# Retention layer: the transposes of q, k and the gated outputs move from TensorE to VectorE, in blocks of 32

### Which function is being tuned?

```python
def retention_branch(x, w_in, w_out):            # 8 heads; q, k 256 wide, v, gate 512 wide per head
    q, k, v, gate = split(x @ w_in)
    q, k = rotary(q), rotary(k)                   # halves t1, t2: t1*cos - t2*sin, t1*sin + t2*cos
    ...                                           # k scaled; chunks of 128 tokens
    def step(R, inp):
        qc, kc, vc = inp
        inner = einsum('bhqd,bhkd->bhqk', qc, kc) * intra_decay
        o = einsum('bhqk,bhkv->bhqv', inner, vc) + einsum('bhqd,bhdv->bhqv', qc, R) * query_decay
        ...
    o = group_norm_heads(o)                       # per head
    y = o * silu(gate)
    return y @ w_out
```

### What does the change do?

q and k of the pairs other than the first (h = p = 0) are no longer turned by TensorE and copied by ScalarE: VectorE turns each in sixteen instructions, each of which transposes eight 32 x 32 blocks from 32 partitions into 32 partitions (`block_turn`), straight into `r_T`. For these pairs q is rotated and turned in k's job (job 1) and k in the first job of v (job 2); before, both were rotated in job 2. Of the eight gated output sets six (the first head's of every pair, the second head's of pairs with p = 0) are turned by VectorE into `r_yT`, which shares its memory with the rotation's temporaries; ScalarE and VectorE then split them from there (`block_hi`, `block_lo`). The two other sets (second head of p = 1) stay with TensorE.

```diff
--- before.py
+++ after.py
@@ -348,6 +348,29 @@
                 wait(act, lt_turned, B + b + 1)
                 nc.scalar.activation(dst(b)[0], mx[:, b % 4, :].rearrange("p (c s) -> p c s", s=S),
                                      ACT.Copy).then_inc(lt_hi_ready, 1)
+
+        def block_hi(act, B, src, dst):
+            B = lin(B)
+            for b in range(2):
+                wait(act, lt_turned, B + b + 1)
+                nc.scalar.activation(dst(b)[0], src[:, 2 * b:2 * b + 2, :], ACT.Copy).then_inc(lt_hi_ready, 1)
+
+        def block_lo(dve, B, src, dst):
+            B = lin(B)
+            for b in range(2):
+                wait(dve, lt_hi_ready, B + b + 1)
+                hi, lo = dst(b)
+                nc.vector.tensor_tensor(lo, src[:, 2 * b:2 * b + 2, :], hi.bitcast(F32), ALU.subtract) \
+                    .then_inc(lt_lo_ready, 1)
+
+        def block_turn(dst, src, n0, n1):
+
+            for n in range(n0, n1):
+                i, j = n // 4, n % 4
+                d = dst[32 * j:32 * j + 32].rearrange("p k (t i c) -> p t k i c", t=NT, i=4)[:, :, :, i, :]
+                last = nc.vector.transpose(d, src[32 * i:32 * i + 32].rearrange(
+                    "p t (k j c) -> p t k j c", j=4, c=32)[:, :, :, j, :])
+            return last
 
         def turn_lo(dve, B, dst, n):
             B = lin(B)
@@ -655,6 +678,7 @@
         r_D = at(9216, 2, S)
         r_cs = at(12032, 2, NT, P)
         r_tmp = at(12544, 4, NT * 2 * P)
+        r_yT = at(12544, 4, S)
         r_st = small(NT, 6)
         r_mv = small(NT, 2)
         r_rs = small(NT)
@@ -1310,20 +1334,26 @@
                 for kind in range(2):
                     for _ in range(4):
                         yield
-                    for b in range(2 * kind, 2 * kind + 2):
+                    for b in range(2 * kind, 2 * kind + 2) if h == p == 0 else ():
                         wait(act, sg("rqk_turned"), pr * 4 + b + 1)
                         A(r_T[:, 2 * b:2 * b + 2, :], mx[:, b, :].rearrange("p (c s) -> p c s", s=S),
                           ACT.Copy).then_inc(sg("rqk_copied"), 1)
-                for _ in range(19):
-                    yield
-                turn_hi(act, Lin(B_RO, [(8, h), (4, p)]), part(lt_a, p * 8), 2)
+                for _ in range(22):
+                    yield
+                block_hi(act, Lin(B_RO, [(8, h), (4, p)]), r_yT, part(lt_a, p * 8))
                 yield
 
             def ret_turn(J, h, p):
 
-                split_hi(act, J, 4, 6)
-                turn_hi(act, Lin(B_RO + 2, [(8, h), (4, p)]), part(lt_a, p * 8 + 4), 2)
-                split_hi(act, J, 6, 12)
+                B, dst = Lin(B_RO + 2, [(8, h), (4, p)]), part(lt_a, p * 8 + 4)
+                if p == 0:
+                    split_hi(act, J, 4, 10)
+                    block_hi(act, B, r_yT, dst)
+                    split_hi(act, J, 10, 12)
+                else:
+                    split_hi(act, J, 4, 6)
+                    turn_hi(act, B, dst, 2)
+                    split_hi(act, J, 6, 12)
 
             for h in range(2):
                 for p in range(2):
@@ -1926,6 +1956,8 @@
                 for kind in range(2):
                     for _ in range(4):
                         yield
+                    if h or p:
+                        continue
                     wait(pe, sg("rot_ready"), pr * 2 + kind + 1)
                     for b in range(2 * kind, 2 * kind + 2):
                         for c in range(2):
@@ -1961,7 +1993,6 @@
                     for _ in range(5 if hh == 0 else 9):
                         yield
                 wait(pe, sg("r_o_taken"), pr * 2 + 2)
-                turn_y(h, p, 0)
                 yield
 
             def ret_turn(h, p):
@@ -1976,11 +2007,10 @@
                     J = Lin(J_RET + 6 * p, [(16, h)])
                     mix = None
                     for c in range(6):
-                        hook = ret_turn(h, 0) if p == 1 and c == 0 else None
                         first = h == p == c == 0
                         if c == 2:
                             mix = ret_mix(h, p)
-                        multiply(pe, J + c, lt_b, (J + c).c % 2, later_normed if first else hook, mix=mix,
+                        multiply(pe, J + c, lt_b, (J + c).c % 2, later_normed if first else None, mix=mix,
                                  fresh=B_LNG if first else None)
                 for c in range(4 - h):
                     J = Lin(J_RET + 12 + c, [(16, h)])
@@ -2563,31 +2593,57 @@
                 TT(r_nat[:, 4 + hh], r_nat[:, 2 + hh], r_nat[:, 4 + hh], ALU.mult) \
                     .then_inc(sg("r_y_ready"), 1)
 
+            def rotate(h, p, rc, kind):
+                pr = Lin(p, [(2, h)])
+                J = Lin(J_RET + 6 * p, [(16, h)])
+                wait(dve, acc_taken[1 - kind], (J + kind).half() + 1)
+                wait(dve, lt_lo_ready, B_RO + 8 * h + 4 * p)
+                v = r_nat[:, kind].rearrange("p t (h d) -> p t h d", h=2)
+                x1, x2 = v[:, :, :, 0:P], v[:, :, :, P:2 * P]
+                tmp = [r_tmp[:, i, :].rearrange("p (t h d) -> p t h d", t=NT, h=2) for i in range(4)]
+
+                def rope(i):
+                    a = r_cs[:, i]
+                    return bass.AP(tensor=a.tensor, offset=a.offset, ap=[a.ap[0], a.ap[1], [0, 2], a.ap[2]])
+                TT(tmp[0], x1, rope(0), ALU.mult)
+                TT(tmp[1], x2, rope(1), ALU.mult)
+                yield
+                TT(tmp[2], x1, rope(1), ALU.mult)
+                rc.link(TT(tmp[3], x2, rope(0), ALU.mult))
+                yield
+                TT(x1, tmp[0], tmp[1], ALU.subtract)
+                TT(x2, tmp[2], tmp[3], ALU.add).then_inc(sg("rot_ready"), 1)
+                wait(dve, sg("rot_ready"), pr * 2 + kind + 1)
+                yield
+
+            def turn_qk(kind):
+
+                for n in (0, 4, 7, 10, 13):
+                    last = block_turn(r_T[:, 4 * kind:4 * kind + 4, :], r_nat[:, kind], n, n + 4 if n == 0 else n + 3)
+                    if n == 13:
+                        last.then_inc(sg("rqk_copied"), 2)
+                    yield
+
+            def q_mix(h, p, rc):
+
+                yield from rotate(h, p, rc, 0)
+                yield from turn_qk(0)
+
             def ret_mix(h, p, rc):
                 pr = Lin(p, [(2, h)])
                 J = Lin(J_RET + 6 * p, [(16, h)])
 
-                for kind in range(2):
-                    wait(dve, acc_taken[1 - kind], (J + kind).half() + 1)
...
-                for _ in range(5):
-                    yield
+                if h == p == 0:
+                    yield from rotate(h, p, rc, 0)
+                    yield from rotate(h, p, rc, 1)
+                    yield
+                    yield
+                else:
+                    yield from rotate(h, p, rc, 1)
+                    yield from turn_qk(1)
+                yield
+                yield
+                yield
                 wait(dve, sg("r_inner"), pr + 1)
                 wait(dve, sg("r_D_loaded"), pr * 16 + 16)
                 TT(r_in[:, :, 0:S], mx[:, 0:2, 0:S], r_D[:, :, :], ALU.mult)
@@ -2617,19 +2673,34 @@
                     for _ in range(4):
                         yield
                 gate_y(J, pr, 0)
-                yield
-                yield
-                yield
-                turn_lo(dve, Lin(B_RO, [(8, h), (4, p)]), part(lt_a, p * 8), 2)
+                wait(dve, sg("r_y_ready"), pr * 2 + 1)
+                yield
+                for i in range(4):
+                    last = block_turn(r_yT, r_nat[:, 4], 4 * i, 4 * i + 4)
+                    if i == 3:
+                        last.then_inc(lt_turned, 2)
+                    yield
+                block_lo(dve, Lin(B_RO, [(8, h), (4, p)]), r_yT, part(lt_a, p * 8))
                 yield
 
             def ret_turn(J, h, p):
 
                 split_lo(dve, J, 4, 5)
                 gate_y(Lin(J_RET + 6 * p, [(16, h)]), Lin(p, [(2, h)]), 1)
-                split_lo(dve, J, 5, 6)
-                turn_lo(dve, Lin(B_RO + 2, [(8, h), (4, p)]), part(lt_a, p * 8 + 4), 2)
-                split_lo(dve, J, 6, 12)
+                B, dst = Lin(B_RO + 2, [(8, h), (4, p)]), part(lt_a, p * 8 + 4)
+                if p == 0:
+                    wait(dve, sg("r_y_ready"), Lin(2 * p + 2, [(4, h)]))
+                    for r in range(4):
+                        split_lo(dve, J, 5 + r, 6 + r)
+                        turned = block_turn(r_yT, r_nat[:, 5], 4 * r, 4 * r + 4)
+                    turned.then_inc(lt_turned, 2)
+                    split_lo(dve, J, 9, 10)
+                    block_lo(dve, B, r_yT, dst)
+                    split_lo(dve, J, 10, 12)
+                else:
+                    split_lo(dve, J, 5, 6)
+                    turn_lo(dve, B, dst, 2)
+                    split_lo(dve, J, 6, 12)
 
             for h in range(2):
                 for p in range(2):
@@ -2646,6 +2717,8 @@
                             splits(J + c, residual_mix())
```

(17 more changed lines are left out.)

### What does the profiler show before the change?

One profiled execution on the slowest core, in us unless ns is written; L12 is line 12 of the kernel. 1 busy time (PEld: TensorE's weight loads), 2 busy tenths in 40 slices (PEclk: granted clock), 3 DMA queues, 4 the chain that ended last, 5 costly groups with the idle time before them and its releaser, 6 DMA issues.

```text
span 2802.6 us, 35198 instructions
## 1 busy us (share of the span) xinstructions
PE 2753.8 (98%) x13014; PEld 2288.1 (82%) x13014; DVE 1599.7 (57%) x1832; ACT 1285.3 (46%) x1598; POOL 83.6 (3%) x100
## 2 busy tenths in 40 slices
PE   8999999999999999999999999999999999999998
PEld 7878888888888888888888888888878888888886
DVE  5555757655655555555555655655575555555556
ACT  5554646444454444344444454455354434444442
POOL 1000101100000000000000000000000000000000
PEclk9999999999999999999999999999999999999999
DMA  8754554556667665665666587696655656666563
GB/s 241 245 166 137 150 143 137 147 156 189 226 183 193 192 190 186 195 188 187 191 186 187 165 159 165 171 166 165 219 171 166 192 168 188 197 174 186 175 211 120
DMA packets 260842, 502.59 MB, mean 179 GB/s; under 512 B 16361, under 2 KB 25097, under 8 KB 259681
## 3 DMA queue, kind: packets, MB, share of 16 engines
q1 hardware_dynamic: 256448, 486.73, 60.1%
q0 software_dynamic: 4096, 13.92, 2.1%
q10 hardware_dynamic: 160, 0.04, 0.0%
HBM read 496.56 MB, written 4.06 MB: 179 GB/s over the span
## 4 chain that ended last, share of the span: by engine, by line
PE 93%; DVE 3%; ACT 2%; issue 1%; DMA 0%; POOL 0%; ACTq 0%; DVEq 0%
PE acc L295 53%; PE acc L301 26%; PE mx L341 1%; DVE w_lo L270 1%; PE acc L1783 1%; PE acc L1782 1%; PE acc L1781 1%; ACT w_hi L262 1%; ACT arena L504 1%; PE mx L477 0%; DVE arena L2164 0%; PE mx L485 0%; DMA res<-in_x 0%; PE mx L1861 0%; PE acc L2001 0%
## 5 line engine op out<-in xcount | busy, mean ns | idle before, releaser
L270 DVE TENSOR_TENSOR w_lo<-raw,w_hi 128x1024 fp32r<-128x1024 f32 x916 | 1123.1, 1227 | 1103.3 <-ACT w_hi L262 1090.1
L262 ACT ACTIVATE w_hi<-raw 128x1024 fp32r<-128x1024 f32 x916 | 970.5, 1060 | 1371.6 <-PE acc L301 1298.9
L295 PE MATMUL acc<-w_hi,lt_b_hi 128*128 128x512 f32 x1792 | 706.9, 394 | 0.0
L295 PE MATMUL acc<-w_hi,lt_b_lo 128*128 128x512 f32 x1792 | 697.8, 389 | 0.0
L295 PE MATMUL acc<-w_hi,lt_a_hi 128*128 128x512 f32 x1664 | 660.2, 397 | 0.0
L295 PE MATMUL acc<-w_hi,lt_a_lo 128*128 128x512 f32 x1664 | 651.9, 392 | 0.0
L301 PE MATMUL acc<-w_lo,lt_b_hi 128*128 128x512 f32 x1792 | 479.3, 389 | 0.0
L301 PE MATMUL acc<-w_lo,lt_a_hi 128*128 128x512 f32 x1664 | 447.0, 391 | 0.8 <-DVE w_lo L270 0.8
L301 PEld LDWEIGHTS acc<-w_lo,lt_b_hi 128*128 128x128 f32 x1792 | 336.3, 188 | 70.3
L295 PEld LDWEIGHTS acc<-w_hi,lt_b_lo 128*128 128x128 f32 x1792 | 336.6, 188 | 69.8 <-issue 1.9
L295 PEld LDWEIGHTS acc<-w_hi,lt_b_hi 128*128 128x128 f32 x1792 | 336.5, 188 | 69.9 <-issue 1.9
(11 more groups left out here) (386 smaller groups left out, 1566.6 us busy)
## 6 DMA issues: line engine op xcount, KB each, us to landing
raw<-in_ret_w_in SPq DMA_DIRECT2D x192, 512.0 KB, 3.8
raw<-in_w_in SPq DMA_DIRECT2D x168, 512.0 KB, 3.6
raw<-in_w_up SPq DMA_DIRECT2D x128, 512.0 KB, 3.7
raw<-in_w_down SPq DMA_DIRECT2D x128, 512.0 KB, 4.4
raw<-in_fox_w_in SPq DMA_DIRECT2D x128, 512.0 KB, 4.6
raw<-in_ret_w_out SPq DMA_DIRECT2D x64, 512.0 KB, 4.0
raw<-in_w_o SPq DMA_DIRECT2D x32, 512.0 KB, 4.2
raw<-in_fox_w_out SPq DMA_DIRECT2D x32, 512.0 KB, 4.4
```

Of the source, the lines that this page charges most:

```text
L262: nc.scalar.activation(w_hi[:, r % 4], raw[:, slot, 2 * half:2 * half + 2, :], ACT.Copy).then_inc(hi_ready, 1)
L270: nc.vector.tensor_tensor(w_lo[:, r % 4], raw[:, slot, 2 * half:2 * half + 2, :], w_hi[:, r % 4].bitcast(F32), ALU.subtract) \
L295: nc.tensor.matmul(acc[par][t][:, :], lt[p][:, kt, t * P:(t + 1) * P], w_hi[:, r % 4, k, :], start=(kt == 0 and p == 0), stop=False)
```

### How fast was the old version?

| | before |
|---|---|
| median of 3 runs | 2805.32 us (2802.76 to 2808.77) |
| the profiled execution's own time | 2804.46 us |
| its span | 2802.6 us |
| TensorE matmul busy | 2753.8 us (98%) |
| TensorE weight load busy | 2288.1 us (82%) |
| VectorE busy | 1599.7 us (57%) |
| ScalarE busy | 1285.3 us (46%) |
| GpSimd busy | 83.6 us (3%) |
| chain that ended last | PE 93%, VectorE 3%, ScalarE 2% |

### Faster or slower?

Change in run time: -0.45%.

The kernel after takes 2794.28 us (median of 6 runs, 2788.57 to 2796.66) against 2805.76 us for the kernel before (median of 6 runs): ratio 0.9955, 95% interval 0.9942 to 0.9968, or 9.0 to 16.3 us less. The profiled execution's span is 2792.6 us, 10.0 less than before.

A forecast was written before the change was run, and what follows sets the result against it. The prediction took TensorE to bound the retention stage. Twelve transpose blocks off it at 0.89 us each make 10.7 us less, with nothing added to TensorE and little given back: 2795 us expected, range 2791.5 to 2799.5.

The forecast's parts named there:

- TensorE sets the end in this stage: Retention stage: TensorE claimed to set the end, busy 702.00 of 702.00 us at granted clock 1.00, VectorE only 396.95 us.
- A block of eight transposes costs 0.89 us, twelve of them 10.7: Retention stage, TensorE: a weight-stream step takes 3.61 us with a block, 2.72 without; removing twelve blocks saves 10.7 us.
- VectorE takes about 80 us more and TensorE does not notice: Retention stage: VectorE's 192 added block transposes, some 80 us, fit its idle 305 us, with nothing added to TensorE.
- The turned q and k are ready steps before the scores read them: Retention stage, hand-off to the scores: VectorE's turning of q and k ends steps before TensorE's scores read it.
- One block transpose takes 0.41 us, so four beside a split make a step 0.15 us too long: VectorE, retention stage: 0.41 us estimated per transpose; four beside a 1.23 us split take 2.87 us against 2.72.
- The way to the other side: Retention stage: transposes of about 1.1 us use up the lead, TensorE waits perhaps 60 us, near 2855 us; slower: chance 0.05.

### Why was the prediction right?

The prediction was 2795 us, 10.7 less than before, within 2791.5 to 2799.5; the kernel took 2794.28, by the medians 11.5 less.

The cause of the gain is TensorE's own time in the 96 transposes that left it. Between two landmarks in the retention stage that both kernels have, 589.87 us became 578.95, 10.92 less. With q and k alone moved it was 5.46 less, with the output sets alone 5.43 less, and with everything moved but the transposes also run on TensorE again, unread, 0.03 more than before (whole kernel: ratio 1.0000, 0.9991 to 1.0009). The hand-offs that changed along the way, q's rotation a job earlier and ScalarE's copies dropped, brought nothing that these runs can see.

Point by point:

- *TensorE sets the end in this stage.* Right: before, it was busy for all of 702 us with no wait in the list, and after for all of 692.
- *A block of eight transposes costs 0.89 us, twelve of them 10.7.* Right: 10.92 / 12 = 0.91 us. The size was read from starts, not from durations: one step of the weight stream took 2.72 us without a block and 3.61 with one. The duration of one transpose, 273 ns, would have given 96 x 0.273 = 26 us: transposes are pipelined, and eight lengthen a step by 0.9 us, not by 2.2.
- *VectorE takes about 80 us more and TensorE does not notice.* Right in outcome: 83.7 us in 192 instructions, while TensorE still has no wait in the stage.
- *The turned q and k are ready steps before the scores read them.* Ready in time, but with less room than that: VectorE finished k 4.2 us ahead of the scores, a step and a half, in each of the three pairs.
- *One block transpose takes 0.41 us, so four beside a split make a step 0.15 us too long.* Too small: it was 0.436 us on average and 0.445 from one to the next, from the second step on nothing overlapped the split, and the step came out at 3.05 us against 2.72, so 0.33 too long. VectorE was late by up to 1.24 us at an output set, twice what four steps of 0.15 make. It cost nothing, as the low parts are made 7.4 us ahead of their use, and 6.08 were left: the margin was wide, the size was not right. The Trainium skill, VectorE: DVE Perf Modes, section The three transpose paths, lists 311 ns for a 128x128 bf16 transpose in 32x32 blocks. Here 128x128 fp32 values are two instructions of 32 partitions, 2 x 0.445 = 0.89 us, so that figure does not carry over to this form, and the measured one decides.
- *The way to the other side: a block transpose of 1.1 us would use up the lead and end near 2855 us.* The mechanism is real, but the duration was not. With three block transposes in the place of each, 1.3 us in all and so more than the 1.1 assumed, the kernel took 2931.61 us in one run: TensorE waited 64.5 us for low parts and 22.6 us for the turned k. No run has 1.1 us, so the price of 60 us itself is not tested; but it was made of waits for low parts alone. In the run, of 137.4 us of longer span 88.3 were waits and 49.1 were the same matmuls taking longer, some 39 of them (an estimate) by a lower granted clock, a term that the prediction did not have.

### What carries over to other kernels?

Where one engine is busy throughout a stage, the gain of moving work off it is the widening of its step between starts, read from one step with the work and one without; it was right here to about 2%, in halves and as a whole. The engine that takes the work over may be nearly eight times as slow at it (83.7 us for 10.9), as it was here, as long as its lateness stays inside the lead with which it produces what the busy engine reads: compare the lateness of a group of steps with that lead, not the busy shares, and do it for every hand-off (here 1.24 of 7.4 us for the low parts, and 4.2 us of room for the turned k). To confirm a gain of 0.2% to 0.4%, measure between two landmarks inside the changed stage; in one profiled execution each, the kernels with half of the change and the one with the transposes put back came within 0.2 us of the sum expected of them there, while spans differed by several microseconds from code that had not changed.

### What did the runs show of the hardware?

When VectorE was made to fall behind, by three block transposes in the place of each, TensorE's waits cost more than their length. After an idle stretch of 3.37 us TensorE's granted clock was 0.50, that is 1.2 of 2.4 GHz, with matmuls of 512 columns starting 0.43 us apart instead of 0.23. From 2060 us to the end 88.3 us of waiting came with 49.1 us more of matmul time, more than half a microsecond for each one waited; some 39 of the 49.1 are the lower clock's, an estimate from 70.6 us of busy time at 0.50 and a few between the levels.

A transpose of eight 32 x 32 blocks of fp32 on VectorE, from 32 partitions to 32 partitions, took 436 ns on average over 192 of them. Eight transposes of 128 x 128 fp32 between the matmuls of a busy TensorE took 0.91 us of its path, 0.114 us each, where the record of one lasts 273 ns.
